# One mixture-of-experts layer: the router's tail rebuilt

## The edit

Five parts, all in `stage_output_router`:

1. The places of the tokens within an expert are counted by wide matmuls (one `below` per tile for all later tiles, and for the total), put out as the tiles' masks come; the transposes of the last tile's input go ahead of the remaining ones.
2. The experts are ranked by the counts of the first four tiles only, while the last tile is still to be routed. Unit counts still come from all five.
3. The plan is made without packing several integers into one number, and with fewer conversions.
4. The one-hots are built for a whole tile in one instruction (one for all five tiles on the row side, then five on the slot side) in place of 20 pairs with four buffers; GpSimd multiplies by the token number.
5. The 20 one-hot matmuls write 32 rows each, and one more matmul with a pattern of ones puts the result on 128 partitions.

Scratch tiles move with it, and `stage_mlstm` uses the semaphores `ss_ready` and `ss_root` in place of two of its own.

```diff
@@ TensorE
-            def router(t):
+            def turn_u2(t):
                 pe.wait_ge(s["u2_ready"], t + 1)
...
+            def logits(t):
                 pe.wait_ge(s["uT2_out"], 2 * t + 2)
...
-            for t in range(NT):
-                for tt in range(t):
-                    pe.matmul(S[0][:, t * NE:(t + 1) * NE], v.ones, mask[:, tt, :], start=(tt == 0), stop=False)
-                if t < NT - 1:
-                    pe.matmul(S[0][:, t * NE:(t + 1) * NE], tri, mask[:, t, :], start=(t == 0), stop=True)
-            for t in range(NT - 1):
-                pe.matmul(S[1][:, 0:NE], v.ones, mask[:, t, :], start=(t == 0), stop=False)
+            def below(t):
+                return pe.matmul(S[0][:, (t + 1) * NE:(NT + 1) * NE].rearrange("p (t e) -> p t e", e=NE), v.ones,
+                                 mask[:, t, :].unsqueeze(1).to_broadcast([P, NT - t, NE]), start=(t == 0),
+                                 stop=(t == NT - 1), skip_group_check=True)
+            def within(t0, t1):
+                return pe.matmul(S[0][:, t0 * NE:t1 * NE].rearrange("p (t e) -> p t e", e=NE), tri, mask[:, t0:t1, :],
+                                 start=False, stop=False, skip_group_check=True)
+            for t in range(NT - 2):
+                pe.wait_ge(s["mask_ready"], t + 1)
+                below(t)
+                if t == 0:
+                    within(0, 1)
+            within(1, NT - 2)
+            turn_u2(NT - 1)
+            pe.wait_ge(s["mask_ready"], NT - 1)
+            below(NT - 2)
+            within(NT - 2, NT - 1).then_inc(s["pos_acc"], 1)
+            logits(NT - 1)
+            pe.wait_ge(s["mask_ready"], NT)
+            within(NT - 1, NT)
+            below(NT - 1).then_inc(s["pos_acc"], 1)
             pe.wait_ge(s["bias_in"], 16)
-            pe.wait_ge(s["wo_read"], NT - 1)
...
-            router(NT - 1)
-            pe.wait_ge(s["mask_ready"], NT)
-            pe.matmul(S[1][:, 0:NE], v.ones, mask[:, NT - 1, :], start=False, stop=True)
-            pe.matmul(S[0][:, (NT - 1) * NE:NT * NE], tri, mask[:, NT - 1, :], start=False, stop=True
-                      ).then_inc(s["pos_acc"], 1)
-            for i in range(NT * TOPK):
-                pe.wait_ge(s["hot_ready"], i + 1)
-                ins = pe.matmul(S[2][:, 0:HOT], hotm[:, i % 4].rearrange("p c u -> p (c u)"), hotd[:, i % 4, :],
-                                start=(i == 0), stop=(i == NT * TOPK - 1))
-                ins.then_inc(s["hot_acc"], 1)
+            pe.wait_ge(s["rows_hot"], 1)
+            for t in range(NT):
+                pe.wait_ge(s["hot_ready"], t + 1)
+                for k in range(TOPK):
+                    ins = pe.matmul(S[2][k * U:(k + 1) * U, 0:HOT], hotm[:, t, k, :], hotd[:, t, k, :],
+                                    start=(t == 0), stop=(t == NT - 1))
+            ins.then_inc(s["hot_acc"], 1)
+            pe.wait_ge(s["hot_ready"], NT + 1)
+            pe.matmul(S[3][:, 0:HOT], rep, half, start=True, stop=True).then_inc(s["hot_acc"], 1)
@@ VectorE
+            dve.wait_ge(s["pos_acc"], 1)
+            early = S[0][:, (NT - 1) * NE:NT * NE]
+            link(dve.scalar_tensor_tensor(key, early, float(U), iota[:, 0:NE], ALU.mult, ALU.subtract))
+            link(dve.memset(key[:, 0:1], 1e6))
...
+            dve.tensor_copy(v.order[0:1, :], id_row[0:1, :]).then_inc(s["order_ready"], 1)
...
+            for t in range(NT - 1):
+                weights(t)
             choose(NT - 1)
-            for t in range(NT):
...
+            weights(NT - 1)
+            dve.wait_ge(s["pos_acc"], 2)
+            link(dve.tensor_scalar(nbi, S[0][:, NT * NE:(NT + 1) * NE], float(U - 1), None, ALU.add))
...
-            dve.wait_ge(s["pos_acc"], 1)
-            c = S[1][:, 0:NE]
-            link(dve.scalar_tensor_tensor(key, c, float(U), iota[:, 0:NE], ALU.mult, ALU.subtract))
...
-            for i in range(NT * TOPK):
-                tt, k = i // TOPK, i % TOPK
-                if i >= 4:
-                    dve.wait_ge(s["hot_acc"], i - 3)
-                dve.tensor_scalar(hotm[:, i % 4], iota[:, 0:U].unsqueeze(1).to_broadcast([P, 4, U]),
-                                  partsf[:, 0, tt, k:k + 1], None, ALU.is_equal)
-                dve.tensor_scalar(hotd[:, i % 4, :], iota[:, 0:HOT], partsf[:, 1, tt, k:k + 1],
-                                  v.const[:, C_TOK + tt:C_TOK + tt + 1], ALU.is_equal, ALU.mult
+            dve.tensor_tensor(hotm, iota[:, 0:U].unsqueeze(1).unsqueeze(1).to_broadcast([P, NT, TOPK, U]),
+                              parts[:, 0].unsqueeze(3).to_broadcast([P, NT, TOPK, U]), ALU.is_equal
+                              ).then_inc(s["parts_ready"], 1)
+            for t in range(NT):
+                dve.tensor_tensor(hotd[:, t], iota[:, 0:HOT].unsqueeze(1).to_broadcast([P, TOPK, HOT]),
+                                  parts[:, 1, t].unsqueeze(2).to_broadcast([P, TOPK, HOT]), ALU.is_equal
                                   ).then_inc(s["hot_ready"], 1)
-            dve.wait_ge(s["hot_acc"], NT * TOPK)
-            dve.tensor_scalar(v.table[:, 0:HOT], S[2][:, 0:HOT], 4.0, quarter[:, 1:2], ALU.mult, ALU.add)
+            dve.wait_ge(s["hot_acc"], 1)
+            dve.tensor_copy(half, S[2][:, 0:HOT]).then_inc(s["hot_ready"], 1)
+            dve.wait_ge(s["hot_acc"], 2)
+            dve.tensor_scalar(v.table[:, 0:HOT], S[3][:, 0:HOT], 4.0, quarter[:, 1:2], ALU.mult, ALU.add)
```

More of the change, by code:

```diff
@@ L1022, in _ @@
                 if i == 6:
-                    act.wait_ge(s["var_ready"], 1)
-                    act.activation(rs[:, 1, :], rs[:, 0, :], ACT.Sqrt).then_inc(s["rs_root"], 1)
+                    act.wait_ge(s["ss_ready"], 2)
+                    act.activation(rs[:, 1, :], rs[:, 0, :], ACT.Sqrt).then_inc(s["ss_root"], 1)
                 act.wait_ge(s["prep_acc"], i + 1)
@@ L1098, in _ @@
             link(ins)
-            dve.tensor_scalar(rs[:, 0, :], mv[:, :, 1], EPS, None, ALU.add).then_inc(s["var_ready"], 1)
-            dve.wait_ge(s["rs_root"], 1)
+            dve.tensor_scalar(rs[:, 0, :], mv[:, :, 1], EPS, None, ALU.add).then_inc(s["ss_ready"], 1)
+            dve.wait_ge(s["ss_root"], 2)
             link(dve.reciprocal(rs[:, 0, :], rs[:, 1, :]))
@@ L1336, in stage_output_router @@
     assert o + 1114 <= 15064
-    cnt = v.cut(21208, 6, NE)
     gs = v.cut(21400, NT, NE)
-    slotf = v.cut(21560, NT, TOPK)
     dummy = v.cut(21580, 2, NE)
@@ L1342, in stage_output_router @@
     v.order = v.cut(2960, NE).bitcast(I32)
[L1343 to L1359, removed]
+    slotf = v.cut(21272, NT, TOPK)
@@ new lines, in stage_output_router @@
+    parts = v.cut(21800, 2, NT, TOPK).bitcast(U32)
+    hotm = v.cut(22764, NT, TOPK, U)
+    hotd = v.cut(23404, NT, TOPK, HOT)
+    NR = 1 + 2 * (KMAX - 1)
+    o = 23404 + NT * TOPK * HOT
+    small = []
+    for n in [NE] * 8 + [NR * NE] * 3 + [KMAX * NL] * 2 + [2 * NS] * 3 + [NE, P, HOT, 2, 2, 2, NR + 1, NR + 1, 2]:
+        small.append(o)
+        o += n
+    assert o <= 27576
+    key, keyT, above, at_expert, at_rank, per, own_need, own_id = (v.cut(small[i], NE) for i in range(8))
+    pack, placed, placed_row = (v.cut(small[i], NR, NE) for i in range(8, 11))
@@ new lines, in stage_output_router @@
+    part_of, part_of_i = v.cut(small[11], KMAX, NL), v.cut(small[12], KMAX, NL).bitcast(U32)
+    seg, seg_end, seg_at = (v.cut(small[i], NS, 2) for i in range(13, 16))
+    rep1, rep, half = v.cut(small[16], NE), v.cut(small[17], P), v.cut(small[18], HOT)
+    quarter = v.cut(small[19], 2)
+    quarter_i, rk = v.cut(small[20], 1).bitcast(U32), v.cut(small[20] + 1, 1)
+    need_sum, id_sum = v.cut(small[21], 1), v.cut(small[21] + 1, 1)
+    placed_sum, thr = v.cut(small[22], NR), v.cut(small[23], NR)
@@ L1360, in stage_output_router @@
+    need_row, id_row = v.cut(21208, NE), v.cut(21240, NE)
+    over = v.cut(21900, KMAX - 1, NT, NE)
     nbi = v.cut(22400, NE).bitcast(U32)
-    base = v.cut(22432, NT, TOPK, NE)
+    base = v.cut(11192, NT, TOPK, NE)
     v.ohw = v.cut(2512, NT, NE)
@@ L1367, in stage_output_router @@
     iota = v.const[:, C_IOTA:C_IOTA + P]
-    ohx = v.cut(23072, NT, TOPK, NE)
+    ohx = v.cut(11832, NT, TOPK, NE)
+    assert 21900 + (KMAX - 1) * NT * NE <= 22400
     two = lambda b: v.psum[:, b:b + 2, :].rearrange("p a n -> p (a n)")
@@ L1473, in _ @@
             pool.tensor_tensor(v.ohw, ohx[:, :, 0], ohx[:, :, 2], ALU.add)
+            pool.wait_ge(s["parts_ready"], 2)
+            pool.tensor_tensor(hotm.rearrange("p t k u -> p t (k u)"), hotm.rearrange("p t k u -> p t (k u)"),
+                               v.const[:, C_TOK:C_TOK + NT].unsqueeze(2).to_broadcast([P, NT, TOPK * U]), ALU.mult
+                               ).then_inc(s["rows_hot"], 1)
         @block.tensor
@@ L1519, in _ @@
                 if t >= 1:
-                    router(t - 1)
-            pe.wait_ge(s["mask_ready"], NT - 1)
-            tri = v.const[:, C_TRI:C_TRI + P]
-            for t in range(NT):
-                for tt in range(t):
```

(136 more changed lines are left out.)

## What the kernel has to compute

```python
logits = einsum('nd,de->ne', t, p['router_w']) + p['router_b']     # t: (640, 1024), 32 experts
vals, idx = lax.top_k(logits, 4)
wts = softmax(vals, axis=-1)
# each (token, choice) gets a place in its expert's rows; then, expert by expert:
hh = t[toks] @ p['w_up'][e] + p['b_up'][e]                          # w_up: 32 x 1024 x 2048
y = (glu * sigmoid(1.702 * glu) * (lin + 1.0)) @ p['w_down'][e] + p['b_down'][e]
out = segment_sum(y * w, row_tok)
```

## Baseline

| | us |
|---|---|
| time, median of 3 runs | 1818.44 (1818.04 to 1818.89) |
| the profiled execution: its own time, its span | 1821.97, 1820.1 |
| TensorE (PE) busy | 1660.2 (91%) |
| VectorE (DVE) busy | 743.0 (41%) |
| chain that ended last: PE line 1941 (up), DMA of `w_down`, PE line 1949 (down) | 24%, 17%, 12% of the span |
| TensorE's clock as granted from 660 to 690 us of the span; from 720 us on | 0.50 of full; 1.00 |

### Its profile

The page is one execution under the profiler, slowest core; times in us unless marked ns, Lnnn a source line. Parts: engine busy times, 40 slices in busy tenths (PEclk is TensorE's granted clock), DMA queues, the critical chain, the costliest instruction groups (busy, mean ns, idle before and its releaser), DMA issues.

```text
span 1820.1 us, 52186 instructions
## 1 busy us (share of the span) xinstructions
PE 1660.2 (91%) x21089; PEld 985.6 (54%) x21090; DVE 743.0 (41%) x2258; ACT 341.8 (19%) x679; POOL 205.5 (11%) x275
## 2 busy tenths in 40 slices
PE   4999999898899956998999999999899998999977
PEld 1555457467775544554555565555455554555533
DVE  1431418437553744432343343343234433333317
ACT  0002212433111110221222222222122221222200
POOL 0000010110002200110111111111011110111126
PEclk9999999899999967999999999999899999999978
DMA  9624140840756258899889879989999999999994
GB/s 350 248 94 168 42 125 21 269 139 15 201 161 171 104 221 357 335 416 417 320 330 417 352 312 420 416 336 417 416 402 418 416 417 416 414 418 417 418 341 172
DMA packets 170557, 538.67 MB, mean 296 GB/s; under 512 B 24810, under 2 KB 75182, under 8 KB 137732
## 3 DMA queue, kind: packets, MB, share of 16 engines
q1 hardware_dynamic: 144080, 501.34, 71.1%
q0 software_dynamic: 7392, 22.81, 3.4%
q10 hardware_dynamic: 19028, 13.77, 2.4%
HBM read 502.57 MB, written 35.17 MB: 295 GB/s over the span
## 4 chain that ended last, share of the span: by engine, by line
PE 38%; DMA 17%; SPq 4%; DVE 1%; issue 1%; ACT 0%; ACTq 0%; POOLq 0%; POOL 0%; DVEq 0%
PE psum L1941 24%; DMA arena<-in_w_down 17%; PE psum L1949 12%; SPq L1852 3%; PE psum L1772 1%; SPq L1857 1%; PE psum L1756 1%; DMA arena<-d_u,arena 0%; PE psum L1763 0%; DVE arena L1809 0%; DVE arena L1801 0%; DVE arena L1803 0%; DVE arena L1798 0%; ACTq L1931 0%; DVE arena L1814 0%
## 5 line engine op out<-in xcount | busy, mean ns | idle before, releaser
L1941 PE MATMUL psum<-arena 128*32 128x192 f32 (+1 forms) x11904 | 673.7, 384 | 39.1 <-DMA arena<-in_w_up 21.7
L1941 PEld LDWEIGHTS psum<-arena 128*32 128x32 f32 x11904 | 394.0, 111 | 317.7 <-issue 45.4
L1949 PE MATMUL psum<-arena 128*32 128x256 f32 x5952 | 344.9, 382 | 14.0 <-DMA arena<-in_w_down 13.9
L2005 DVE STREAM_TRANSPOSE arena<-psum 128x320 f32<-128x320 f32 (+1 forms) x186 | 83.7, 450 | 549.7 <-PE psum L1941 549.7
L1949 PEld LDWEIGHTS psum<-arena 128*32 128x32 f32 x5952 | 182.2, 110 | 148.9 <-DVE arena L2018 31.9
L1924 ACT ACT_TABLE_LOAD x93 | 119.3, 1283 | 253.1 <-issue 224.7
L1924 ACT ACTIVATE arena<-arena 128x160 f32<-128x160 f32 (+1 forms) x186 | 57.6, 310 | 392.2 <-DVE arena L2010 392.2
L428 PE MATMUL psum<-arena 128*128 128x512 f32 (+1 forms) x320 | 115.1, 521 | 0.7 <-DMA arena<-in_w_in 0.7
L1900 POOL COPY arena<-arena 128x1 uint32 (+1 forms) x94 | 17.0, 181 | 863.9 <-DVE arena L1999 841.7
L1903 POOL DMA_INDIRECT arena<-d_u,arena x94 | 92.1, 979 | 74.0 <-POOL arena L1900 74.0
L428 PEld LDWEIGHTS psum<-arena 128*128 128x128 f32 x320 | 56.9, 190 | 59.0 <-issue 57.3
(11 more groups left out here) (396 smaller groups left out, 1422.8 us busy)
## 6 DMA issues: line engine op xcount, KB each, us to landing
arena<-in_w_up SPq DMA_DIRECT2D x128, 2048.0 KB, 20.0
arena<-in_w_down SPq DMA_DIRECT2D x64, 2048.0 KB, 30.8
arena<-in_w_ada SPq DMA_DIRECT2D x10, 2048.0 KB, 19.4
d_y<-arena ACTq DMA_DIRECT2D x372, 32.0 KB, 5.8
arena<-in_w_in SPq DMA_DIRECT2D x5, 2048.0 KB, 7.7
d_y<-arena SPq DMA_DIRECT2D x1, 10240.0 KB, 33.4
arena<-in_cache_ckv SPq DMA_DIRECT2D x8, 1024.0 KB, 6.0
arena<-d_q SPq DMA_DIRECT2D x32, 144.0 KB, 3.5
```

Of the source, the lines that this page charges most:

```text
L1941: ins = pe.matmul(S[h][c * U:(c + 1) * U, 0:2 * U * (b1 - b0)].rearrange("p (g b j) -> p g b j", g=2, j=U), xT[:, 2 * q + k, :], up[par][q ...
L1949: ins = pe.matmul(Y[c * U:(c + 1) * U, 0:256], hidT[:, n, :], down[par][n // 4][:, n % 4, c * 256:(c + 1) * 256], start=(n == 0), stop=(n ...
L2005: dve.transpose(wide, S[h][:, 0:2 * U * w]).then_inc(s["h_turned"], 1)
```

## Timing with the edit

Faster: a run takes 0.56% less time than it did.

The changed kernel takes 1808.89 us (median of 6 runs, 1805.7 to 1810.8) against 1818.66 us for the kernel before, run beside it: a ratio of 0.9944, 95% interval 0.9931 to 0.9957, so about 10 us faster. The profiled execution took 1810.8 us; its span is 11.1 us shorter than that of before.

What follows compares the result with a forecast made beforehand. The prediction took a chain of short VectorE and TensorE steps to bound the router's tail: about 17 us saved there, less 1.5 us for the clock, plus 1.5 us for order: 1818.4 - 15.5 + 1.5 = 1804.4 us, range 1786 to 1826.

Steps and rivals of the forecast that it cites:

- The last tile first: Router's tail: the last tile's transposes go ahead of the count matmuls, 10 us earlier, less 1.5 us for VectorE's added work.
- The plan without packing: Plan in the router's tail: ranking and unpacking steps leave it, 14.6 us becomes an estimated 9.5 us, 5 us saved.
- The wide one-hots: One-hots in the router's tail, up to the table's instruction: 9.65 us should become 6 us, 3.5 us saved.
- A slower clock in the first unit: First unit of the experts' stage: 1.5 us of the tail's gain given back for a slower clock.
- The order of the experts: Experts' stage: ranking by 512 of 640 tokens swaps some experts, so waits grow or shrink; 1.5 us net charged.
- The way to the other side: Experts' stage: swapped experts add two or three unit times of waiting, about 1828 us; slower by over 0.2% had chance 0.16.

## Afterwards

### Why the prediction was right, and which of its terms were off

The direction and the range held: 1804.4 us was forecast, with 1786 to 1826, and 1808.89 us was measured. The main cause of the outcome: the router's tail, a chain of short steps on which the start of the experts waits, became 18.57 us shorter (54.95 to 36.38 us from the fourth tile's choice to the first expert's matmul), and one unit of 10.36 us was moved, by ranking the experts on four of five tiles, from a place where it cost 1 us to a place where it cost 10. With two entries of the list of ranks exchanged, which puts that unit back and changes nothing else of the code, the changed kernel took 1799.21 us, and from the first expert's matmul on it was 11.0 us shorter with the same tail.

**The last tile first, 8.5 us forecast.** It gave 10.31 us. The forecast tied all of it to the place of the last tile's transposes. With these alone put back behind the fourth tile's counts and the bias transposes, 7.99 us remained and the kernel took 1812.9 us. So the place was worth 2.32 us, and the bulk came with the rest: tiles are counted as their masks arrive, in wide matmuls, while TensorE had nothing else to do, and VectorE does four tiles' weights before the last choice (1.1 us). What the counts give without the new place was not run. The gain was sized well, its reason only in part.

**The plan without packing, 5 us forecast.** It gave 4.79 us (14.58 to 9.79 us).

**The wide one-hots, 3.5 us forecast.** They gave 2.96 us (9.65 to 6.69 us, up to the table's instruction). VectorE's part fell from 9.1 us for 40 instructions to 4.8 us for six. Two things changed with that: there are fewer instructions to start, and they write fewer elements (3080 per partition in place of 5000, since the row side no longer writes each pattern four times). No run separates the two. The one instruction on 640 elements took 0.82 us. The Trainium skill, "VectorE: DVE Perf Modes", section "⚠️ The TRN2 errata — SBUF-src ops pay a fixed extra latency per instruction", gives (N+151)/0.96 ns for an fp32 add of two tensors; for the comparison of 640 elements here that makes an estimate of 0.824 us, and the trace agrees.

**A slower clock in the first unit, 1.5 us charged.** This had the wrong sign. Before, the first unit began at a granted clock of 0.54 and took 12.8 us; after, it began at full clock and took 10.57 us. In these stretches (length, then busy PE, PEld, DVE, ACT and POOL with counts, TensorE's granted clock, DMA share, GB/s) the kernel before comes first:

```profile
705.00:710.00 5.00, 0.40 (x2) 0.01 (x1) 0.45 (x1) 0.00 (x0) 0.00 (x0) 0.77 1.00 414
710.00:715.00 5.00, 5.00 (x44) 1.95 (x48) 0.18 (x1) 0.00 (x0) 1.15 (x2) 0.54 1.03 415
```

```profile
687.00:692.00 5.00, 2.89 (x7) 1.10 (x5) 0.45 (x1) 0.00 (x0) 0.00 (x0) 0.97 1.02 418
692.00:697.00 5.00, 4.93 (x80) 2.71 (x84) 0.54 (x2) 0.00 (x0) 1.16 (x2) 1.00 1.00 407
```

Before, TensorE was busy with the one-hot matmuls for 8.83 of the 9 us from 691 to 700 (granted clock 0.64), and the clock was 1.00 from 700 to 705 us, under the fillers, which are matmuls that only keep TensorE busy; TensorE was then idle for 4.6 us, and the clock was back near half when the unit came. After, the fillers began at half clock (0.50 from 682 to 687 us), took 6.44 us in place of 4.53, and reached closer to the unit (2.18 us idle). The start of the second unit moved by 20.16 us where that of the first had moved by 17.93.

**The order of the experts, 1.5 us charged.** It cost 10.0 us. This is the term that was mis-sized, and the reason why the gain was 10 us and not 20. The prediction named the way (places swap, waits change by a unit or so), and priced it as a mean over both signs, in place of asking which places can be hit. The two places that were hit are of two kinds. At the fourth short expert, the DMA engines carry loads without a break, and TensorE waits for them with or without the unit (with it, before, TensorE was busy for 4.73 us from 840 to 850, the DMA at 414 GB/s); taken out of the old kernel there, the unit saved 1.2 us. A stretch of that wait in the changed kernel, same columns, has TensorE busy for 4.80 of 10 us (at half clock) and the DMA at 415 GB/s:

```profile
820.00:830.00 10.00, 4.80 (x40) 1.59 (x40) 0.00 (x0) 0.00 (x0) 0.00 (x0) 0.50 1.01 415
```

So the clock is not full all the way from 720 us on, as the table ahead of the change has it; before, too, it was 0.84 from 850 to 860 us.

At both places the next load in the queue that issues them (SP's) goes into the slots of the very expert that is running. At the fourth, the queue waited for no unit, since the loads in front of it were still being issued. At the sixteenth, they had just landed: with one unit more the queue waited 30.4 us for TensorE in place of 20.1, the DMA engines were left at 102 GB/s for 10 us, and everything behind came 10 us later. Exchanged in the kernel before, the same two entries made it 0.45% slower (0.14% to 0.77%), with the same gap (95 GB/s). That the waits behind the early start are what costs the time is ruled out: with the start as early and the unit put back, the experts' stage was 11.0 us shorter.

The way to the other side that the prediction named, swapped experts that add unit times of waiting, is what happened, with one unit in place of the two or three that would have turned the sign. That the time came out only 4.5 us from the forecast is in part luck: the order cost 8.5 us more than it was charged with, while the tail gave 1.6 us and the first unit 3.7 us more than forecast.

**What the early ranking was worth.** With the ranking by all five tiles put back and the rest of the change kept, the tail was 0.93 us longer and the experts' stage 11.57 us shorter; the kernel took 1802.75 us, 6 us less than with the early ranking. The loads that the early ranking lets start sooner were not what the second unit waited for.

### What to carry to other kernels

Where loads and compute alternate through a ring of slots, a unit of work is not worth its time everywhere. In this kernel a unit of 10.36 us cost 1.2 us where the transfers are the ones waited for, and all of it where it held the slot that the next queued load was waiting for. Before an order of work is made from partial data to win a microsecond, look for the places in the stage behind where the DMA rate falls, and see whether the order can move work there. And a chain of short instructions gets shorter by waiting for less (counting while the data come in) and by fewer, wider instructions, which the timeline shows step by step even where the page shows the same shares.

### What was not expected of the hardware

The five filler matmuls in front of the first unit (ten entries in the rows below) took 4.53 us before and 6.44 us after, yet it was the kernel with the slower fillers that had the faster first unit. Timeline of before:

```profile
700.87 4.53 PE L1979 MATMUL psum<-arena 128*128 128x512 f32 x10 [0.69 <-PEq L1372]
...
710.00 2.36 PE L1941 MATMUL psum<-arena 128*32 128x320 f32 x16 [4.60 <-DVE arena L1999]
```

and after:

```profile
683.45 6.44 PE L1998 MATMUL psum<-arena 128*128 128x512 f32 x10 [0.68 <-PEq L1376]
...
692.07 7.11 PE L1960 MATMUL psum<-arena 128*32 128x320 f32 x128 [2.18 <-DVE arena L2018]
```

Before, TensorE was idle for 4.60 us ahead of the unit and was granted 0.54 of the clock in the unit's first 5 us; after, it was idle for 2.18 us and had the full clock. The fillers that started cold reached further towards the work for which they were put there. The other traces repeat it: with the two entries exchanged in the kernel before, the fillers took 4.53 us, the idle time was 4.03 us and the clock 0.66 in the first 5 us; in the three variants of the changed kernel the fillers took 6.75 to 6.93 us, the idle time was 1.77 to 2.39 us and the clock 1.00. No run varied the fillers alone, so this is a reading of the traces.
